# Reordered waits in a two-layer kernel, and every other group of second one-hot rows on GpSimd

## The diff under test

Eight things. (1) At the start 6 filler products instead of 10, three pairs of transposes before the first product instead of two, and VectorE splits the second weight chunk before it sums the squares. (2) In layer 1's attention ScalarE copies both halves of the transposed softmax rows; VectorE copied the second. (3) The column sums of the LRU output are taken after chunk 1 of out1, not 2. (4) ScalarE gates the hot1 rows before a pending Gelu. (5) GpSimd makes the hot2 rows of every odd group, one tensor_scalar for each of 8 tokens. (6) In layer 2 the gains of the head norms are applied by ScalarE, in its copies after the transposes, as columns; VectorE does each norm of four heads in one operation instead of four. (7) The factors of g0 and gu are brought to all partitions inside a product, and ScalarE's and VectorE's order is changed to match. (8) A weight split is put between the two rope norms of uq, and the dilated flips wait one step more.

```diff
@@ tensor_program
-            hold_clock(3, 10)
-            for q in range(2):
+            hold_clock(3, 6)
+            for q in range(3):
                 two_flips(q)
-                stacked_product("rec", n, h, h_groups(0), (conv, n + 1), {} if n else {4: lambda: two_flips(2), 8: lambda: two_flips(3)})
+                stacked_product("rec", n, h, h_groups(0), (conv, n + 1), {} if n else {4: lambda: two_flips(3)})
...
-                if i == 2:
+                if i == 1:
                     open_bank(7, (rs_mean, 2))
...
-                        e.wait_ge(hot2_dve, i + 1)
+                        if SECOND_BY_GPSIMD[i]:
+                            e.wait_ge(hot2_pool, count(SECOND_BY_GPSIMD, i))
+                        else:
+                            e.wait_ge(hot2_dve, count(SECOND_BY_GPSIMD, i, False))
...
-            factor_on_all(2, (bc_in, 2))
-                stacked_product("g0", n, h, h_groups(2), (g0_in, n + 1))
+                stacked_product("g0", n, h, h_groups(2), (g0_in, n + 1), {} if n else {12: lambda: factor_on_all(2, (bc_in, 2))})
...
-                                    {} if i + n else {8: lambda: flip_quarter(3, 3)})
-                    if i + n == 0:
-                        factor_on_all(3, (bc_in, 3))
+                                    {0: {8: lambda: flip_quarter(3, 3)}, 1: {8: lambda: factor_on_all(3, (bc_in, 3))}}.get(i0 + n, {}))
@@ scalar_program
-                             ).then_inc(p_act[b], 1)
+                             ).then_inc(pt_first[b], 1)
+                if sink:
+                    e.wait_ge(p_mm[b], 2 * g + 2)
+                    e.activation(pt_buf[:, 2:4, :, :].rearrange("p j k q -> p (j k q)"), psum[att_bank(b) + 1][:], ACT.Copy
+                                 ).then_inc(pt_second[b], 1)
...
+                    gates_on_hot(PT * p + n)
                     gelu_of_u()
                     if gated == 0 and n in HIGH_0:
                         gate_hi(0, HIGH_0[n])
-                    gates_on_hot(PT * p + n)
...
-                        copy_bank(dst[:, t0:t0 + 4, b * P:(b + 1) * P], side_bank(f), 4).then_inc(cflip_in, 1)
+                        copy_bank(dst[:, t0:t0 + 4, b * P:(b + 1) * P], side_bank(f), 4, col(gain)).then_inc(cflip_in, 1)
@@ vector_program
-                e.wait_ge(p_mm[b], 2 * g + 2)
-                e.tensor_copy(pt_buf[:, 2:4, :, :].rearrange("p j k q -> p (j k q)"), banks[1][:]).then_inc(p_dve[b], 1)
+                if sink is None:
+                    e.wait_ge(p_mm[b], 2 * g + 2)
+                    e.tensor_copy(pt_buf[:, 2:4, :, :].rearrange("p j k q -> p (j k q)"), banks[1][:]).then_inc(pt_second[b], 1)
...
+            split_to(1)
             e.tensor_tensor_reduce(out=xn[:, 1, :], in0=x[:, 1, :], in1=x[:, 1, :], scale=1.0, scalar=0.0, op0=ALU.mult,
                                    op1=ALU.add, accum_out=first_sums[1]).then_inc(*own.next())
-            split_to(1)
...
-                scaled_sum(ps[:], "rec", n, 1).then_inc(*own.next())
+                sum_of_halves(ps[:], "rec", n).then_inc(*own.next())
+                if n == 0:
+                    ahead("rec", 1)
+                    e.wait_ge(bc_in, 1)
+                e.wait_ge(dve_step, own.n)
+                e.tensor_tensor(ps[:], ps[:], rec_bc[:], ALU.mult).then_inc(*own.next())
...
-                        if i >= 3:
-                            e.wait_ge(hot_mm, 2 * (i - 2))
-                        hot_rows(hot2_of(i)[:], 1, 8 * i, 8).then_inc(hot2_dve, 1)
+                        if not SECOND_BY_GPSIMD[i]:
+                            if i >= 3:
+                                e.wait_ge(hot_mm, 2 * (i - 2))
+                            hot_rows(hot2_of(i)[:], 1, 8 * i, 8).then_inc(hot2_dve, 1)
...
-                    for i in range(4):
-                        last = e.scalar_tensor_tensor(out=dst[:, i, :], in0=src[:, i, :], scalar=rec[:, i:i + 1],
-                                                      in1=row(gain), op0=ALU.mult, op1=ALU.mult)
-                    last.then_inc(hn_in, 1)
+                    e.tensor_tensor(dst, src, rec.unsqueeze(2).broadcast_to([P, heads, width]), ALU.mult).then_inc(hn_in, 1)
...
+                        if b == 0:
+                            split_to(GEMMS["uq"].chunk[j] + N_SPLIT)
...
-                for _ in range(5):
+                for _ in range(6):
...
-                        scaled_sum(tmp[:], f"gu{part}", n, 3).then_inc(silu_sum, 1)
+                        if i:
+                            scaled_sum(tmp[:], f"gu{part}", n, 3).then_inc(silu_sum, 1)
                     else:
+                        if i == 0:
+                            scaled_sum(tmp[:], "gu0", 0, 3).then_inc(silu_sum, 1)
@@ gpsimd_program
+            for i in range(EIGHTS):
+                if SECOND_BY_GPSIMD[i]:
+                    e.wait_ge(turn_in, i // (EIGHTS // 2) + 1)
+                    if i >= 3:
+                        e.wait_ge(hot_mm, 2 * (i - 2))
+                    for k in range(8):
+                        hot = e.tensor_scalar(hot2_of(i)[:, k, :], row("iota"), by_choice[:, 1, 8 * i + k:8 * i + k + 1], None, ALU.is_equal)
+                    hot.then_inc(hot2_pool, 1)
```

More of the change, by code:

```diff
@@ L52 @@
 COLS = [("conv_w", 4 * LT), ("conv_b", LT), ("fwd_ba", LT), ("fwd_bx", LT), ("fwd_lam", LT),
-        ("bwd_ba", LT), ("bwd_bx", LT), ("bwd_lam", LT), ("g_lru_out", LT), ("b_gate_2", 2 * KT), ("g_mix", KT), ("g_attn_out", AW // P)]
-ROWS = [("sink", NQ), ("g_q_nope_2", NOPE), ("g_q_rope_2", ROPE), ("g_k_nope_2", NOPE),
-        ("g_k_rope_2", ROPE), ("g_q_dil_2", 128), ("g_k_dil_2", 128), ("iota", N_KEYS)]
+        ("bwd_ba", LT), ("bwd_bx", LT), ("bwd_lam", LT), ("g_lru_out", LT), ("b_gate_2", 2 * KT), ("g_mix", KT), ("g_attn_out", AW // P),
+        ("g_q_nope_2", 1), ("g_k_nope_2", 1), ("g_q_dil_2", 1), ("g_k_dil_2", 1)]
+ROWS = [("sink", NQ), ("g_q_rope_2", ROPE), ("g_k_rope_2", ROPE), ("iota", N_KEYS)]
 def offsets(table):
@@ L203 @@
 GATED_BY_VECTOR = [i >= EIGHTS // 2 and i % 2 == 1 for i in range(EIGHTS)]
+SECOND_BY_GPSIMD = [i % 2 == 1 for i in range(EIGHTS)]
 STORE_AT = {s + 1: len(e) for s, e in EIGHTS_AT.items()}
@@ L262, in build @@
         lru_w_in, subk_in, g_out = sems("lru_w_in"), sem("subk_in"), sems("g_out", 4)
-        g_in, gf_in, dist_in, out_done = sem("g_in"), sem("gf_in"), sem("dist_in"), sem("out_done")
+        g_in, gf_in, out_done = sem("g_in"), sem("gf_in"), sem("out_done")
         act_step, dve_step, pool_step = sem("act_step"), sem("dve_step"), sem("pool_step")
@@ L278, in build @@
         s_mm, s_top, s_exp, p_mm = sems("s_mm"), sems("s_top"), sems("s_exp"), sems("p_mm")
-        p_act, p_dve, o_mm, o_rows = sems("p_act"), sems("p_dve"), sems("o_mm"), sems("o_rows")
+        pt_first, pt_second, o_mm, o_rows = sems("pt_first"), sems("pt_second"), sems("o_mm"), sems("o_rows")
         gate_in, gelu_in, ylru_in, ylru_sq = sem("gate_in"), sem("gelu_in"), sem("ylru_in"), sem("ylru_sq")
@@ L289, in build @@
         best_in, pick_exp, picked_in, turn_mm, turn_in = sem("best_in"), sem("pick_exp"), sem("picked_in"), sem("turn_mm"), sem("turn_in")
-        hot1_in, hot1_act, hot1_dve, hot2_dve, hot_mm, stage_in = (sem(n) for n in (
-            "hot1_in", "hot1_act", "hot1_dve", "hot2_dve", "hot_mm", "stage_in"))
+        hot1_in, hot1_act, hot1_dve, hot2_dve, hot2_pool, hot_mm, stage_in = (sem(n) for n in (
+            "hot1_in", "hot1_act", "hot1_dve", "hot2_dve", "hot2_pool", "hot_mm", "stage_in"))
         u_sum, u_act, gate_mul, hid_hi_in, hid_lo_in, gf_mul, y_sq = sem("u_sum"), sem("u_act"), sem("gate_mul"), sem("hid_hi_in"), sem("hid_lo_in"), sem("gf_mul"), sem("y_sq")
@@ L315, in build @@
         ident = at("ident", o, [P, P]); o += 4 * P
-        cols = at("cols", o, [P, N_COLS]); o += 4 * N_COLS
+        cols = at("cols", o, [P, N_COLS]); o += -(-4 * N_COLS // 32) * 32
         rows = at("rows", o, [P, N_ROWS]); o += 4 * N_ROWS
@@ L692, in attention @@
                 for pair in range(2):
-                    open_bank(banks[pair], ((p_act, p_dve)[pair][b], g + 1))
+                    open_bank(banks[pair], ((pt_first, pt_second)[pair][b], g + 1))
                     turn(banks[pair], [s_buf[:, 2 * pair + k // 2, k % 2 * P:(k % 2 + 1) * P] for k in range(4)]
@@ L697, in attention @@
                 open_bank(banks[0], (o_rows[b], g + 1))
-                e.wait_ge(p_act[b], g + 1)
-                e.wait_ge(p_dve[b], g + 1)
+                e.wait_ge(pt_first[b], g + 1)
+                e.wait_ge(pt_second[b], g + 1)
                 for j in range(4):
@@ L982, in dil_flips @@
                 yield
+                yield
                 yield from flip_heads(dk_rows, lambda n, b: (hn_in, HEADS["dil", 2 + n, b]), 16)
@@ L1052, in half_of, with copy_bank @@
                 return e.activation(dst, bank_of(name, n)[:, S:2 * S], ACT.Copy)
-            def copy_bank(dst, bank, tiles):
```

(47 more changed lines are left out.)

## The computation

```python
# layer 1
h = rms_norm(x, g_mix[l]); proj = h @ w_in[l]
q, k, v, x_gate, x_rec = jnp.split(proj, splits, axis=-1)
y_attn = windowed_gqa_sink(rope(q), rope(k), v, sink[l])
c = centred_depthwise_conv(x_rec, conv_w[l], conv_b[l])
y_lru = jax.nn.gelu(x_gate) * (rg_lru(c, ..., False) + rg_lru(c, ..., True))
y = jnp.concatenate([rms_norm(y_attn, g_attn_out[l]), rms_norm(y_lru, g_lru_out[l])], axis=-1)
x = x + y @ w_out[l]
x = x + peer(rms_norm(x, g_ffn[l]), w_pq[l], sub_k1[l], sub_k2[l], u_emb[l], v_emb[l])
# peer: top 16 of 128 keys on each side, top 16 of their 256 sums, 8 heads: 128 experts a token
#   out[t] = sum_e gates[t, e] * gelu(x[t] . u_emb[idx[t, e]]) * v_emb[idx[t, e]]
# layer 2
q_nope = rms_norm_2(q_nope, g_q_nope); k_nope = rms_norm_2(k_nope, g_k_nope)
qd = rms_norm_2(q_d.reshape(B, S, DIL_HEADS, DIL_DIM), g_q_dil)
kd = rms_norm_2(k_d.reshape(B, S, DIL_HEADS, DIL_DIM), g_k_dil)
y_a = mla_attention(...) @ w_o_mla; y_b = dilated_attention(qd, kd, vd) @ w_o_dil
x = x + (g[:, :, 0] * y_a + g[:, :, 1] * y_b) @ w_o
gt, up = jnp.split(rms_norm_2(x, g_ffn) @ w_gate_up, 2, axis=-1)
return x + (jax.nn.silu(gt) * up) @ w_down
```

## Where the time went without the edit

| | us |
|---|---|
| time, median of 3 runs | 3315.66 (3315.08 to 3317.45) |
| the profiled execution's own time | 3316.21 |
| its span in the profile | 3314.4 |
| TensorE busy | 3277.8 (99%), granted clock 0.999 |
| VectorE busy | 2073.0 (63%) |
| ScalarE busy | 1565.6 (47%) |
| GpSimd busy | 44.7 (1%) |
| 480 to 650 us (expert products with one-hot groups): TensorE, VectorE, ScalarE busy | 165.49, 157.52, 118.97 of 170 |
| one hot group of 8 rows on VectorE (128x1024) | 1.217, 64 of them |
| TensorE between two one-hot bursts of 32 products, from 664.27 to 673.40 | 9.13 |

### Its profile

How to read it: one execution, slowest core, us unless ns; L and a number is a source line. 1 busy time by engine, 2 the same in 40 slices (tenths; PEclk the granted TensorE clock), 3 DMA queues, 4 the chain that set the end, 5 groups by cost and what they waited for, 6 DMA issues and landing times.

```text
span 3314.4 us, 41733 instructions
## 1 busy us (share of the span) xinstructions
PE 3277.8 (99%) x17588; PEld 2809.0 (85%) x17588; DVE 2073.0 (63%) x2245; ACT 1565.6 (47%) x1932; POOL 44.7 (1%) x48
## 2 busy tenths in 40 slices
PE   8999999999999999999999999999999999999999
PEld 7878988898888888888888887788898888888887
DVE  7786799876555555555566656557665565545554
ACT  5764457664444434343443445445444444334442
POOL 1000000000000000000000001000000000000000
PEclk9999999999999999999999999999999999999999
DMA  6444446686565555555566554434555455555554
GB/s 217 162 140 178 153 169 207 197 241 242 181 226 191 208 187 201 213 188 211 193 221 233 182 188 178 140 142 153 184 197 194 176 181 189 191 193 187 184 193 169
DMA packets 119370, 628.00 MB, mean 189 GB/s; under 512 B 10001, under 2 KB 43409, under 8 KB 46993
## 3 DMA queue, kind: packets, MB, share of 16 engines
q1 hardware_dynamic: 119184, 625.34, 53.8%
HBM read 606.43 MB, written 18.87 MB: 189 GB/s over the span
## 4 chain that ended last, share of the span: by engine, by line
PE 92%; DVE 5%; ACT 2%; DMA 1%; issue 1%; POOL 0%; SPq 0%; ACTq 0%; DVEq 0%
PE bank L575 28%; PE bank L516 15%; PE bank L517 15%; PE bank L518 15%; PE bank L576 14%; PE bank L818 1%; DVE w_lo L1677 1%; PE bank L583 1%; ACT w_hi L1040 1%; PE bank L702 1%; DVE hot L2119 1%; DMA w_raw<-in_u_cols 1%; PE bank L650 0%; ACT hot L1340 0%; PE bank L935 0%
## 5 line engine op out<-in xcount | busy, mean ns | idle before, releaser
L1677 DVE TENSOR_TENSOR w_lo<-w_raw,w_hi 128x2048 fp32r<-128x2048 f32 (+1 forms) x552 | 1263.2, 2288 | 897.6 <-ACT w_hi L1040 897.4
L575 PE MATMUL bank<-h,w_hi 128*128 128x512 f32 x4224 | 1498.6, 399 | 6.2 <-DVE w_lo L1677 3.9
L1040 ACT ACTIVATE w_hi<-w_raw 128x2048 fp32r<-128x2048 f32 (+1 forms) x552 | 1054.1, 1910 | 689.1 <-PE bank L518 575.5
L576 PE MATMUL bank<-h,w_lo 128*128 128x256 f32 x4224 | 1185.4, 281 | 0.0
L575 PEld LDWEIGHTS bank<-h,w_hi 128*128 128x128 f32 x4224 | 794.0, 188 | 200.7 <-DVE w_lo L1677 4.3
L576 PEld LDWEIGHTS bank<-h,w_lo 128*128 128x128 f32 x4224 | 798.6, 189 | 0.5
L518 PE MATMUL bank<-w_hi,hid_lo 128*128 128x512 f32 x1376 | 535.3, 389 | 0.0
L516 PE MATMUL bank<-w_hi,hid_e 128*128 128x512 f32 x896 | 349.0, 390 | 0.2 <-DVE hid_lo L2172 0.2
L517 PE MATMUL bank<-w_lo,hid_e 128*128 128x512 f32 x896 | 348.7, 389 | 0.0
L518 PEld LDWEIGHTS bank<-w_hi,hid_lo 128*128 128x128 f32 x1376 | 258.3, 188 | 53.7
L516 PEld LDWEIGHTS bank<-w_hi,hid_e 128*128 128x128 f32 x896 | 168.2, 188 | 35.5 <-issue 0.6
(11 more groups left out here) (318 smaller groups left out, 3180.7 us busy)
## 6 DMA issues: line engine op xcount, KB each, us to landing
w_raw<-in_u_cols SPq DMA_DIRECT2D x128, 1024.0 KB, 4.9
w_raw<-in_v_rows SPq DMA_DIRECT2D x128, 1024.0 KB, 4.8
w_raw<-in_w_gu SPq DMA_DIRECT2D x88, 1024.0 KB, 4.8
w_raw<-in_w_down SPq DMA_DIRECT2D x44, 1024.0 KB, 4.8
w_raw<-in_w_gate SPq DMA_DIRECT2D x40, 1024.0 KB, 4.8
w_raw<-in_w_dil SPq DMA_DIRECT2D x24, 1024.0 KB, 4.8
w_raw<-in_w_out SPq DMA_DIRECT2D x16, 1024.0 KB, 4.8
w_raw<-in_w_pq SPq DMA_DIRECT2D x16, 1024.0 KB, 4.8
```

What stands on the lines that cost most here:

```text
L575: e.matmul(psum[g.bank[n]][:], hi[:, cut:cut + P], both, start=t == 0, stop=False)
L576: last = e.matmul(psum[g.bank[n]][:, 0:S], lo[:, cut:cut + P], a[:, t, 0, :], start=False, stop=t == g.tiles - 1)
L1040: e.activation(w_hi[i % N_SPLIT][:, 0:n], w_raw[i % N_RAW][:, 0:n], ACT.Copy).then_inc(w_hi_in, 1)
L1677: e.tensor_tensor(w_lo[s][:, 0:n], w_raw[i % N_RAW][:, 0:n], w_hi[s][:, 0:n].bitcast(F32), ALU.subtract).then_inc(w_lo_in, 1)
```

## A guess before measuring

TensorE was taken to bound the kernel, busy 3277.8 of 3314.4 us. Savings on its waits of 15 us, less 2 for waits that reappear, gave 3302 us, 8 times in 10 between 3296 and 3309.

## Measured

About level: a run takes 0.20% more time than it did.

The changed kernel takes 3322.6 us (median of 17 runs, 3319.74 to 3324.95), the kernel before 3316.3 us beside it (17 runs, 3310.34 to 3319.88). The ratio is 1.0020, with a 95% interval of 1.0014 to 1.0027: slower by a small amount that the interval sets apart from no change. The profiled execution took 3322.18 us, with a span of 3320.3 us.

A forecast was written before the change was run, and what follows sets the result against it.

The forecast's parts named there:

- so both fit: Second half: GpSimd's eight rows take 2.5 us, or nearer 8; TensorE comes back for two groups every 9 us.
- The way to the other side: GpSimd rows over 1.1 us or w_lo subtractions stretched; sixteen groups late by 1.5 us each, about 3325 us; slower 0.06.
- The sum of the reorderings: TensorE's waits over the kernel: 15 us saved, less 2 us for waits that reappear one step later.
- ScalarE's earlier gating: Before the one-hot products: ScalarE gates its rows first, not after a Gelu; 3.5 of a 4.7 us wait saved.
- The factor products inside products: Waits of 2.8 and 1.5 us before the factor products, now inside a product; 4 us saved.
- The second weight chunk: Wait on w_lo: VectorE splits this chunk before it sums the squares; 2.5 of 2.7 us saved.
- The four fillers: Four of ten filler products at the start removed, 1.6 us if x has landed by then; counted as 1 us.
- The moves in the second layer and the softmax copies: Layer 2 moves and softmax copies given to ScalarE, before waits of one to three microseconds; 1 us saved.
- the 2 us that I had taken off: Taken off the 15 us for waits that reappear one step later, since ScalarE gets more copies in order.
- The column sum one chunk earlier: 3.5 us wait before the LRU output's column sums, behind a bank attention had just filled; 3 us saved.

## Afterwards

### Why the prediction was wrong

The change gave every second group of hot2 rows to GpSimd and moved a number of waits. I forecast 3302 us, faster by 14; it took 3322.6 us, slower by 6.

- **What failed: that GpSimd's rows fit into TensorE's step ("so both fit").** I reckoned eight rows on GpSimd at 2.5 us, or near 8 us if each instruction cost as much as GpSimd's smallest ones (eight times 756 ns are in fact 6.0 us), and held that against the 9 us after which TensorE comes back for the next two groups, one of them GpSimd's. A row that nothing held up took 0.6 us, so eight took 4.8, well within this bound. But beside VectorE's instructions with two inputs in SBUF most rows took 1.3 to 2.7 us, and the group that TensorE waited for took 13.9 us. The overlap was what I had wrong: I had the stretch's load on VectorE (93% busy) before me, and took it as a reason to relieve VectorE, not as the time in which GpSimd's eight instructions would be held up.
- **The sum that was missing** can be made from the trace of before. In a step of 9.1 us there VectorE's instructions with two SBUF inputs take 8.1 us: four one-hot instructions (4.62), one that gates (1.21), one w_lo subtraction (2.28). With one of the four given away 7.0 are left, so by this estimate GpSimd has 2.2 us to itself for rows that need 4.8. One instruction of 1.9 us for the whole group fits there. VectorE's timeline of such a step in the kernel before (the 0.41 us has one input in PSUM):

```profile
671.07 1.21 DVE L2147 TENSOR_TENSOR hot<-hot,by_choice 128x1024 f32<-128x1024 f32 x1
672.20 2.28 DVE L1677 TENSOR_TENSOR w_lo<-w_raw,w_hi 128x2048 fp32r<-128x2048 f32 x1
674.40 0.41 DVE L1690 TENSOR_TENSOR acts<-bank,acts 128x256 f32<-128x256 f32 x1
674.74 4.62 DVE L2119 TENSOR_TENSOR hot<-rows,by_choice 128x1024 f32<-128x1024 f32 x4
```

- **The main cause of the measured outcome** is this: eight short GpSimd instructions a group, each liable to wait behind VectorE's two-operand work, in the half where two groups are due every 9.1 us. Taking GpSimd's rows out of the change, with all else left, gave 3303.8 us instead of 3322.6: 18.8 us. Putting them alone into the kernel before cost 16.8 us. Using GpSimd in the first half alone gave 3300.3 us. One GpSimd instruction of 128x1024 a group, in the same buffers and with rows of zeros, gave 3303.8 us.
- **The mechanism.** GpSimd's row took 0.6 us with VectorE idle and also beside VectorE instructions with one SBUF input. All 42 rows of the changed kernel that took longer overlapped a VectorE instruction with two, and ended 0.38 to 0.49 us after such an instruction had ended. The one long instruction was held up only once, 3.0 us at most against 1.9, and then VectorE's instruction behind it took 2.9 us instead of 1.2. The Trainium skill ("SBUF — State Buffer", sections "Who interferes with whom" and "Summary: rules for kernel authors") says that a VectorE instruction with two SBUF inputs contends with a GpSimd instruction that reads SBUF, and that the second of the two to issue is blocked fully until the first has finished. The trace agrees in both directions with these durations. Not so for GpSimd's short rows: one that began 0.1 us before a w_lo subtraction lengthened it by 0.13 us, to 2.42, and not by the row's 0.6. That the operands decide rests on the instructions that the traces hold; no run changed VectorE's.
- **How 14 us of waiting became 18 us.** In the profiles the kernel without GpSimd's rows is 17.8 us shorter than the change (3302.5 against 3320.3 us). TensorE's waits before the one-hot products differ by 14.0 us (15.1 against 1.1). The rest, about 4 us, is put down to slower work, by subtraction: among the one-hot products of the changed kernel the granted clock was 0.5 in three stretches, 13.7 us in all, and without GpSimd's rows in none.
- **The way to the other side was named, at the right size, and given too small a chance.** I named rows of over 1.1 us each or w_lo subtractions stretched, sixteen groups late by 1.5 us each, 3325 us, and gave slower 0.06. The rows of the second half took 1.14 us on average; the w_lo subtractions were hardly stretched (19 ns in the median, 0.13 us at most). But the lateness was not spread over sixteen groups: it came in three waits of 4 to 5 us with the low clock behind them, 18.8 us against my 24. That 3325 is so near 3322.6 is partly luck.
- **The sum of the reorderings held, partly by luck.** I took 13 us for all of them; alone they brought 13.1. ScalarE's earlier gating was put at 3.5 us: the wait fell from 4.7 to 1.1. The factor products inside products were put at 4: waits of 2.8 and 1.5 us are gone. The second weight chunk was put at 2.5: its wait fell from 2.7 to 1.1, and a later one on w_lo of 0.9 is gone. The four fillers were put at 1: they took 1.06 us less (2.93 instead of 3.99). The moves in the second layer and the softmax copies were put at 1: waits of 1.3 and 1.0 us are gone and 2.7 us became 2.0, together 3.0. Waits of 2.1 us for h at the start, of which the forecast says nothing, are gone. These uncounted gains and the 2 us that I had taken off make up for the next term.
- **One term was wrong in sign.** The column sum one chunk earlier was put at 3 us saved. It waited 5.5 us instead of 3.5, since VectorE had not finished the reduction it sums. With the sum put back, the same stretch of the profile was 1.2 us shorter; the times (3302.8 and 3303.8 us, on two chips) do not decide it.

### What to carry to other kernels

Before giving GpSimd work beside a busy VectorE, see what VectorE does in just that stretch. What GpSimd's work takes when nothing holds it up has to fit into the time that VectorE's instructions with two SBUF inputs leave (here 4.8 us into 2.2), and many short instructions are held up more than one long one (by 4 us a group on average against about 1). Compare the slowest batch with its deadline, not the mean with the mean; here the first half of the groups had the room and the second had not. VectorE was 93% busy, but TensorE hardly waited for it there; relieving it in the first half brought nothing that the intervals decide.

When a change has several parts, a small total can hide two large ones. Here -13.1 and +16.8 us alone made +6.3 together, and either one alone was an easy measurement.

### What the runs showed of the hardware

- One GpSimd comparison of 128x128 took 0.60 us unhindered, one of 128x64 0.44 us, and a subtraction of 128x1024 1.9 us: half the elements saved only a quarter of the time.
- Beside back-to-back VectorE instructions with two SBUF inputs GpSimd got one instruction done in about 2.4 us, often after two VectorE instructions of 1.2 us and not after one. VectorE paid little for rows of 128: its w_lo subtractions took 2.28 to 2.42 us there, against 2.28 to 2.29 before. For one instruction of 128x1024 it paid 1.5 to 1.7 us: 2.68 to 2.91 us instead of 1.21.
- Beside VectorE instructions with one SBUF input (MAX8, FIND_INDEX8, MATCH_REPLACE8, an addition whose other input is in PSUM) GpSimd's row took 0.60 us, as with VectorE idle.
- TensorE's granted clock fell from 1.0 to 0.5 (from 2.4 to 1.2 GHz) around idle times: in the changed kernel 2.0 us into one of 5.5 us, 3.8 us into one of 5.0, and 0.8 and 0.3 us after the end of two of 4.2 us. It stood at 0.5 for 10.2, 6.8, 3.4 and 3.4 us. After the column sum's wait of 5.5 us, which ended at 228.6 us, products of 128x512 started 0.43 us apart until about 235 us, and 0.23 us apart from then on. The rows of the page show these shapes as busy all the while, so this cost appears in no list of waits. After one idle time of 2.0 us, at 165 us, it fell to 0.5 for 3.4 us in the kernel without GpSimd's rows and did not fall in the changed one.
- In the list of waits, three long ones that GpSimd had ended stood elsewhere: one under "issue", two under a VectorE instruction that had ended 0.5 us earlier. Only GpSimd's own timeline showed them for what they were.
